# Triangular inversion: carrying the transposed factor by its own update instead of by transposes

## What was changed

Every level now updates both `Tm` and `TTm` by a product and a subtraction. The transposes of `Tm` and their copies into `TTm` are gone; a second update product, from X and `TTm`, is there in every level, with its own PSUM bank, and VectorE subtracts it from half the columns of `TTm`. The first product of a level waits for the subtractions of both.

```diff
--- before.py
+++ after.py
@@ -548,24 +548,18 @@
                     B.filled(last, ("U", l, t))
                     some(kv if t else rest, 1)
 
-                    def X_(lv, g):
-                        pe.wait_ge(c_ready, 10 * (TT * l + t) + lv * 2 + g + 1)
-                        if lv == 0:
-                            pe.wait_ge(t_ready, TT * l + t + 1)
-                        else:
-                            B.wait_evacuated(pe, ("Z", l, t, lv - 1, g))
-                        bank = open_work(("X", l, t, lv, g))
-                        for h in range(4 * g, 4 * g + 4):
-                            last = pe.matmul(bank[:, (h % 4) * P:(h % 4 + 1) * P], Cm[:, h, :], Tm[:, h, :], start=True, stop=True)
-                        B.filled(last, ("X", l, t, lv, g))
-
                     for lv in range(5):
-                        b2 = 2 << lv
                         for g in range(2):
-                            if lv:
+                            pe.wait_ge(c_ready, 10 * (TT * l + t) + lv * 2 + g + 1)
+                            if lv == 0:
+                                pe.wait_ge(t_ready, TT * l + t + 1)
+                            else:
                                 B.wait_evacuated(pe, ("Z", l, t, lv - 1, g))
-                                transposes(("TT", l, t, lv - 1, g), [Tm[:, h, :] for h in range(4 * g, 4 * g + 4)])
-                            X_(lv, g)
+                                B.wait_evacuated(pe, ("ZT", l, t, lv - 1, g))
+                            bank = open_work(("X", l, t, lv, g))
+                            for h in range(4 * g, 4 * g + 4):
+                                last = pe.matmul(bank[:, (h % 4) * P:(h % 4 + 1) * P], Cm[:, h, :], Tm[:, h, :], start=True, stop=True)
+                            B.filled(last, ("X", l, t, lv, g))
                         if t == 0 and lv == 0:
                             some(rest, 1)
                         elif t == 0:
@@ -573,18 +567,20 @@
                                 pe.wait_ge(mem_in_s, 16 * (l + 1))
                             g, mt = divmod(lv - 1, TT)
                             transposes(("mT", l, mt, g), [mem_raw[:, mt, (4 * g + i) * P:(4 * g + i + 1) * P] for i in range(4)])
+                        b2 = 2 << lv
                         for g in range(2):
                             B.wait_evacuated(pe, ("X", l, t, lv, g))
-                            if lv:
-                                B.wait_evacuated(pe, ("TT", l, t, lv - 1, g))
-                            bank = open_work(("Z" if lv < 4 else "ZT", l, t, lv, g))
+                            if lv < 4:
+                                bank = open_work(("Z", l, t, lv, g))
+                                for h in range(4 * g, 4 * g + 4):
+                                    last = pe.matmul(halves(bank[:, (h % 4) * 64:(h % 4 + 1) * 64], b2), TTm[:, h, :], half_cols(Xm[:, h, :], b2, 0),
+                                                     start=True, stop=True)
+                                B.filled(last, ("Z", l, t, lv, g))
+                            bank = open_work(("ZT", l, t, lv, g))
                             for h in range(4 * g, 4 * g + 4):
-                                o = halves(bank[:, (h % 4) * 64:(h % 4 + 1) * 64], b2)
-                                if lv < 4:
-                                    last = pe.matmul(o, TTm[:, h, :], half_cols(Xm[:, h, :], b2, 0), start=True, stop=True)
-                                else:
-                                    last = pe.matmul(o, Xm[:, h, :], half_cols(TTm[:, h, :], b2, 1), start=True, stop=True)
-                            B.filled(last, ("Z" if lv < 4 else "ZT", l, t, lv, g))
+                                last = pe.matmul(halves(bank[:, (h % 4) * 64:(h % 4 + 1) * 64], b2), Xm[:, h, :], half_cols(TTm[:, h, :], b2, 1),
+                                                 start=True, stop=True)
+                            B.filled(last, ("ZT", l, t, lv, g))
                     for g in range(2):
                         B.wait_evacuated(pe, ("ZT", l, t, 4, g))
 
@@ -1179,13 +1175,11 @@
                     copy(U_, ("U", l, t), scale=-1.0)
                     for lv in range(5):
                         for g in range(2):
-                            if lv:
-                                copy(TTm[:, 4 * g:4 * g + 4, :], ("TT", l, t, lv - 1, g))
                             copy(Xm[:, 4 * g:4 * g + 4, :], ("X", l, t, lv, g))
                         if t == 0:
                             if lv:
                                 mem_hi(l, *divmod(lv - 1, TT))
-                            diff_proj(("Z" if lv < 4 else "ZT", l, t, lv, 0))
+                            diff_proj(("ZT", l, t, lv, 0))
                     for par in range(2):
                         r = slice(64 * par, 64 * par + 64)
                         copy(aiT[r, :, :], ("ai", l, t, par), lambda b, r=r: b[r, :])
@@ -1612,12 +1606,15 @@
                             bank = B.wait_filled(dve, name)
                             mc = m.rearrange("p h (n q b) -> p h n q b", q=2, b=b2)[:, :, :, q, :]
                             B.release(dve.tensor_tensor(mc, mc, bank[:, 0:256].rearrange("p (h n b) -> p h n b", h=4, b=b2), SUB), name)
-                        which = ("Z", Tm, 0) if lv < 4 else ("ZT", TTm, 1)
-                        ahead((which[0], l, t, lv, 0))
+                        ahead(("ZT", l, t, lv, 0))
                         for g in range(2):
-                            name = (which[0], l, t, lv, g)
-                            sub(which[1][:, 4 * g:4 * g + 4, :], name, which[2])
-                            B.wait_evacuated(dve, name)
+                            hs = slice(4 * g, 4 * g + 4)
+                            if lv < 4:
+                                sub(Tm[:, hs, :], ("Z", l, t, lv, g), 0)
+                            sub(TTm[:, hs, :], ("ZT", l, t, lv, g), 1)
+                            if lv < 4:
+                                B.wait_evacuated(dve, ("Z", l, t, lv, g))
+                            B.wait_evacuated(dve, ("ZT", l, t, lv, g))
                             if t == 0 and lv and g == 0:
                                 mem_lo(l, *divmod(lv - 1, TT))
                         if next(qk_steps, "end") == "end" and t:
```

## The computation

```python
def rwkv7_step(state, inp):
    r, w, k, v, kk, a = inp
    sa = jnp.einsum('bhij,bhj->bhi', state, -kk)
    state = state * w[:, :, None, :] + sa[..., None] * (kk * a)[:, :, None, :] + v[..., None] * k[:, :, None, :]
    y = jnp.einsum('bhij,bhj->bhi', state, r)
    return state, y

for l in range(DEPTH):
    ...
    x = x + jnp.concatenate([y_rwkv, y_diff], axis=-1) @ out_proj[l]
    x = x + memory_cross_attention(h, m, xattn_wq[l], xattn_wkv[l], xattn_wo[l], xattn_q_norm[l], xattn_k_norm[l])
    ...
```

## The kernel as it stood

| | |
|---|---|
| Time, median of 3 | 2159.37 us (2151.59 to 2160.39) |
| Profiled execution | 2160.39 us, span 2158.5 us |
| TensorE busy | 1961.0 us, 91% |
| VectorE busy | 1601.8 us, 74% |
| ScalarE busy | 1228.4 us, 57% |
| GpSimd busy | 106.4 us, 5% |
| Mean granted TensorE clock | 0.956 |
| TensorE's share of the chain that ended last | 77% |

### Its profile

How to read it: one execution, slowest core, us unless ns; L and a number is a source line. 1 busy time by engine, 2 the same in 40 slices (tenths; PEclk the granted TensorE clock), 3 DMA queues, 4 the chain that set the end, 5 groups by cost and what they waited for, 6 DMA issues and landing times.

```text
span 2158.5 us, 30411 instructions
## 1 busy us (share of the span) xinstructions
PE 1961.0 (91%) x9976; PEld 1633.0 (76%) x9976; DVE 1601.8 (74%) x2058; ACT 1228.4 (57%) x1591; POOL 106.4 (5%) x91
## 2 busy tenths in 40 slices
PE   5888879869997889979859999999999999999998
PEld 4678767669986578857647878878787887878886
DVE  4776576544445686576558989899998989989897
ACT  3542354334443433364217777777787787778775
POOL 1021310000000011310000000000000000000000
PEclk9899999989998899999969999999999999999999
DMA  7430044335554330024138999999899999989994
GB/s 253 132 107 20 11 135 154 97 109 183 179 184 120 118 107 20 11 88 147 58 136 302 384 324 363 338 349 372 311 382 322 365 339 350 374 311 381 321 364 166
DMA packets 223193, 474.34 MB, mean 220 GB/s; under 512 B 15573, under 2 KB 40657, under 8 KB 222725
## 3 DMA queue, kind: packets, MB, share of 16 engines
q1 hardware_dynamic: 217920, 458.49, 60.6%
q0 software_dynamic: 1648, 9.96, 1.4%
q10 hardware_dynamic: 3541, 4.79, 0.7%
HBM read 468.44 MB, written 1.05 MB: 218 GB/s over the span
## 4 chain that ended last, share of the span: by engine, by line
PE 77%; DVE 15%; issue 3%; ACT 3%; DMA 0%; ACTq 0%; DVEq 0%
PE psum L381 21%; PE psum L383 21%; PE psum L382 21%; PE psum L405 2%; PE psum L824 2%; DVE w_lo L336 2%; DVE st L1358 2%; PE psum L559 1%; PE psum L834 1%; DVE SH L1381 1%; DVE NB L1352 1%; ACT w_hi L331 1%; PE psum L868 1%; DVE w_lo L351 1%; PE psum L726 1%
## 5 line engine op out<-in xcount | busy, mean ns | idle before, releaser
L381 PE MATMUL psum<-w_hi,h_hi 128*128 128x512 f32 (+1 forms) x1992 | 768.5, 386 | 42.3 <-DVE w_lo L336 15.6
L382 PE MATMUL psum<-w_lo,h_hi 128*128 128x512 f32 (+1 forms) x1992 | 748.5, 376 | 0.0
L383 PE MATMUL psum<-w_hi,h_lo 128*128 128x512 f32 (+1 forms) x1992 | 747.5, 375 | 0.0
L381 PEld LDWEIGHTS psum<-w_hi,h_hi 128*128 128x128 f32 x1992 | 384.9, 193 | 129.4 <-issue 31.2
L336 DVE TENSOR_TENSOR w_lo<-ring,w_hi 128x1024 fp32r<-128x1024 f32 x202 | 247.6, 1235 | 275.1 <-ACT w_hi L331 273.9
L382 PEld LDWEIGHTS psum<-w_lo,h_hi 128*128 128x128 f32 x1992 | 384.8, 193 | 67.0 <-issue 4.5
L383 PEld LDWEIGHTS psum<-w_hi,h_lo 128*128 128x128 f32 x1992 | 384.0, 193 | 67.9
L331 ACT ACTIVATE w_hi<-ring 128x1024 fp32r<-128x1024 f32 x202 | 212.5, 1057 | 355.5 <-PE psum L383 331.6
L351 DVE TENSOR_TENSOR w_lo<-ring,w_hi 128x1024 fp32r<-128x1024 f32 x144 | 171.7, 1221 | 13.5 <-ACT w_hi L347 8.2
L347 ACT ACTIVATE w_hi<-ring 128x1024 fp32r<-128x1024 f32 x144 | 151.1, 1060 | 28.0 <-PE psum L383 27.9
L351 DVE TENSOR_TENSOR w_lo<-dproj,w_hi 128x1024 fp32r<-128x1024 f32 x120 | 145.9, 1223 | 26.4 <-ACT w_hi L347 22.7
(11 more groups left out here) (288 smaller groups left out, 2470.7 us busy)
## 6 DMA issues: line engine op xcount, KB each, us to landing
ring<-in_expert_w_gu SPq DMA_DIRECT2D x128, 512.0 KB, 5.3
SH<-in_expert_w_gu SPq DMA_DIRECT2D x120, 512.0 KB, 5.7
proj<-in_expert_w_gu SPq DMA_DIRECT2D x104, 512.0 KB, 6.0
dproj<-in_expert_w_gu SPq DMA_DIRECT2D x72, 512.0 KB, 5.7
dproj<-in_expert_w_down SPq DMA_DIRECT2D x72, 512.0 KB, 4.9
ring<-in_expert_w_down SPq DMA_DIRECT2D x64, 512.0 KB, 5.1
ring<-in_in_proj SPq DMA_DIRECT2D x48, 512.0 KB, 3.8
ring<-in_dense_w_gu SPq DMA_DIRECT2D x44, 512.0 KB, 3.5
```

What stands on the lines that cost most here:

```text
L381: pe.matmul(o, h[0], w[0], start=start, stop=False, skip_group_check=True)
L382: pe.matmul(o, h[0], w[1], start=False, stop=False, skip_group_check=True)
L383: return pe.matmul(o, h[1], w[0], start=False, stop=stop, skip_group_check=True)
```

## Timing with the edit

The edit cost 1.0% of the run time.

The changed kernel took 2176.97 us (median of 4, 2176.53 to 2181.39) against 2156.8 us before: ratio 1.0100, 95% interval 1.0073 to 1.0128, so slower by 20 us. Timed again, it took 2177.35 us against 2154.36 us, ratio 1.0095 (1.0073 to 1.0117). The prediction was 2168 us.

A forecast was written before the change was run, and what follows sets the result against it. It took TensorE to bound the 20 inversion levels, or late VectorE where normalization work sits between them. Cost up to 14.4 us, less what comes back, was put at net 0.55 us in 16 levels, 8.8 us: 2168 us, range 2157 to 2178.

The forecast's parts named there:

- Levels bound by TensorE: Inversion levels where VectorE has little else to do: two products replace two transpose groups, +0.9 us a level.
- Levels bound by VectorE: Inversion levels with normalization work between them, VectorE late: two added subtractions cost 0.84 us a level.
- What comes back: Behind a late subtraction, next level's products skip the transposes: 0.9 us less, of which the added subtraction takes 0.42 back.
- The PSUM bank: First tile: last update product must take the memory transposes' bank, about 0.7 us in each of eight levels.
- The rival: Most levels bound by VectorE's late subtraction, shorter chain returns over 1 us each: 5 us faster, 2154 us; faster by over 0.5%: 0.04.

## Review

### Why the prediction was wrong

It named the direction and the mechanisms, but its sum, +8.8 us, was less than half of what came: the changed kernel took 2177 us against 2157 (+20.2 us) and, in the second timing, 2177.4 against 2154.4 (+23.0 us). The time itself lies inside the stated range (2157 to 2178 us), near its end; that is in part luck, as the sum started from 2159.37 us for the kernel before, which took 2156.8 and 2154.36 us beside the changed one.

**The main cause.** Making the transposed factor by product and subtraction costs more than making it by transposes. It shows in the four stretches of the trace in which the inversion runs (two layers, two token tiles). With neither transposes nor the new update they took 146.6 us; with the transposes of before, eight and two ScalarE copies in each level but the first, 149.4 us; with the added products alone 155.9 us; with products and subtractions, as changed, 166.0 us. So the transposed factor cost 2.8 us before and costs 19.4 us now, a net of 16.6 us. These are single profiled executions at different granted clocks. Less their lost clock (length times one minus the granted clock) the four sums are 131.3, 137.5, 147.4 and 152.4 us: 6.2 us before and 21.1 us now, a net of 14.9 us, 16.1 us for the products and 5.0 us for the subtractions. As they stand the two parts are 9.3 and 10.1 us, so the net is well shown and the split between the two is an estimate. A part of the net came through one PSUM bank, and the rest of the 20 to 23 us goes with a lower granted clock outside the inversion; both are taken up below.

**Levels bound by TensorE: +0.9 us each. Right.** From one level's first product X to the next it went from 4.46 to 5.42 us, and stayed at 5.42 us when the subtraction was left out.

**Levels bound by VectorE: +0.84 us of subtractions. Right in size, charged only in part.** Before the last level of the second layer's second tile the late group of subtractions takes 1.58 us instead of 0.87. All 32 added subtractions are 13.4 us of VectorE's work (0.42 us each), and the stretches grew by 10.1 us with them, by 5.0 us less the lost clock.

**What comes back, and what it pays for: the step that failed.** The prediction took 0.9 us in each of 16 levels, 14.4 us, and then took 5.6 us off for the shorter way behind a late subtraction, the PSUM bank already paid from it. Less the lost clock the stretches grew by 14.9 us: on balance nothing came back. The shorter way itself is there. In the second layer's second tile the way from the late subtraction to the update product got shorter by 0.40 us (4.82 to 4.42), near the 0.48 us forecast, and to the next subtraction by 0.30 us (5.93 to 5.63), in the first layer's by 0.02 us (5.65 to 5.63). But only a level behind a late VectorE has it, and the lower clock stayed: TensorE still idled about 2 us ahead of X, and X took 3.6 us (1.57 and 1.81 us in its two groups before). The second tiles grew by 6.1 us, 0.77 us for each of eight levels, where 0.55 us was put.

**The PSUM bank: seen, but hardly added to the sum.** In the first tiles the last update product takes the bank of the memory transposes. The prediction put that at 0.7 us in each of eight levels, 5.6 us, "largely from what came back". Even if each of 16 levels gave back 0.48 us, 14.4 less 7.7 is 6.7 us, so a sum of 8.8 us holds only 2.1 us for the bank; the prediction's own terms in full make 12.3 us. With the memory transposes moved behind the first update product, so that the last one no longer took their bank, the two first-tile stretches fell by 10.0 us, and by 4.9 us less the lost clock, with all the added work still in them. With both update products in one bank, another way to the same order, they fell by 11.1 and 6.0 us. So the wait alone had about the size forecast, but it had to be added in full: it used up what else came back. The rest of the fall is clock. The two first tiles took 85.1 us before, and 85.5 and 84.4 us in these two kernels, but the kernel before lost 8.6 us there to the clock and these two 5.1 us each: less it, 3.8 and 2.7 us of added cost remain.

The 0.7 us also rested on TensorE's own wait, and more hangs on it. Only six levels have the wait, as the last level does not update `Tm`. VectorE needs the delayed product to end the level, and stood idle 0.87 us for it, 1.74 us in the fourth level. Its normalization work started only behind that. And in the second level the X behind the wait ran at half clock for the most part, 3.33 us instead of 2.00 in the second layer; in the fourth level it had done so before the change, too.

**The granted clock: put at nothing.** The stretches explain 14.9 us less the lost clock, 16.6 us as they stand; the medians show 20 to 23. At the same mean clock (0.955 to 0.958) the changed kernel was 12 to 16 us slower than the kernel before. But it ran at 0.953 to 0.958 and the kernel before at 0.955 to 0.963, and some 5 to 8 us go with that. As far as the profiles show they lie outside the stretches: there eight profiled executions of these kernels range from 2003 to 2024 us, and from 1923 to 1928 us less the lost clock, while inside them the lost clock was 12.0 us before and 13.7 and 12.0 us in the two profiles of the changed kernel. One profile can't show the shift itself, as outside the stretches these three lost 83.2, 79.7 and 90.0 us; it shows in the executions. Within the kernel before an execution at 0.962 took 2149.61 us and one at 0.956 took 2161.91. Why the changed kernel was granted less was not found; no run varied the clock alone. The same clock hid the repair: with the memory transposes moved, the kernel took 2174.94 us, not to be told from the changed kernel's median, but 5 to 8 us less than the changed kernel at like clock (2174.68 to 2175.8 us at 0.952 to 0.953 against 2180.95 to 2182.84 us at 0.953).

**The rival, that shorter chains make the kernel faster (2154 us).** It falls: in no stretch of the changed kernel did the time go down, and where the wait of a level's first product was loosened the second tiles gained only 0.9 and 0.4 us.

### What to carry to other kernels

Count a buffer that rotates over a fixed set by its order of use: when a step gets one more buffer, list which earlier user each new one must wait for, and follow that wait to the engine that needs the result, not only to the engine that waits. Work is charged, and repaid, at its busy time only where its engine sets the pace. In a level that TensorE bounds the added products cost 1.77 us (5.42 against 3.65 us without them), their full time, and the transposes 0.81 us (4.46 against 3.65). Over all stretches the products, some 28 us of busy TensorE, made 9 to 16 us, and the transposes, 14 us of it, 3 to 6 us. Add up the terms of a forecast one by one: a cost that is to be paid out of a gain still has to be taken from that gain in the sum. And a repair that shows up in its stretch of the trace is to be timed as a whole and compared at like granted clock, as the clock can take it back later.

### What the runs showed of the hardware

TensorE's granted clock behind a short idle time was not the same in all kernels. About 2 us of idle time ahead of the last level of layer 1, tile 2, was followed by 3 to 4 us at 0.5 (1.2 GHz) in the kernel as changed, and by some 17 us at 0.5 in both kernels in which the first tile's waits were gone, although TensorE was busy for 3.37 to 4.00 us of each 4 us behind that idle time. Nor is it a matter of those two kernels alone: a second profile of the changed kernel has some 10 us at 0.5 behind the first tile of layer 2, about 845 to 856 us. Each of these is one profiled execution; what made the difference was not found.

The Trainium skill, page "TensorE: Matmul & The Clock Gate", section "What's actually happening", lists two states of the clock, 1.2 and 2.4 GHz. These traces agree: every stretch of granted clock in the eight profiles is at 0.5 or at 1.0, and the sixteen records of X took 2.00 us at the upper level and up to 3.73 us where most of them fell into the lower one.
